# Two more casts on GpSimd and the weight scaling on VectorE in the grouped-query stage of a hybrid block

## The chip, the cores and the metric

The kernel runs on one core of a Trainium2 chip. The metric is the device time of one execution in microseconds. It is measured in three runs, and one more execution is recorded by the profiler. The engines are PE (TensorE matmul), PEld (its weight loads), DVE (VectorE), ACT (ScalarE), POOL (GpSimd) and SP (SyncE, which issues the DMAs). Each runs its own instructions in order and waits for the others by semaphores.

## The reference

One transformer layer mixes three things (a long convolution, grouped-query attention, neighbourhood attention), projects them out, and ends with a gated feed-forward network. The change lies in the grouped-query attention and in the preparation of the output projection's weights:

```
def attend(q, k, v):
    B, Lq, H, hd = q.shape
    kvh = k.shape[2]
    qg = q.reshape(B, Lq, kvh, H // kvh, hd)
    s = jnp.einsum('bqkgd,bskd->bkgqs', qg, k).astype(jnp.float32) * ATTN_SCALE
    p = jax.nn.softmax(s, axis=-1).astype(v.dtype)
    o = jnp.einsum('bkgqs,bskd->bqkgd', p, v)
    return o.reshape(B, Lq, H * hd)

def gqa_latent(q, k, v):      # 8 blocks of 128 queries
    ...
    o = lax.map(lambda qi: attend(qi, k, v), qb)

mix_l = jnp.concatenate([hyo_l, gqa_l, na_l], axis=-1) @ w_out[l]
```

There are 8 query heads, 2 key heads, 64 columns a head, 1024 latent and 256 context keys.

## The kernel before

Float32 products are made from float16 parts: a value is split into a high part (its cast to float16) and a second part (the value less its high part), and PE multiplies the parts.

The grouped-query stage is a list of 160 **steps**. A **group** is one block of 128 queries with one key head: 16 groups (0 to 15) of 10 steps each. Step i of a group treats **tile** i, 128 keys against 4 heads x 128 queries (a 128x512 tile, tiles 0 to 9). For every step the engines do this:

- PE (`step_scores`, `chunk`, `step_weigh`): two 128x512 matmuls for the scores; one 128x512 (or two 128x256) for a later group's row maxima, 13 steps ahead; then nine small matmuls that multiply by the values the probabilities of the tile **four steps earlier** (`LAG` = 4). Tile 8 is thus weighed in step 2 of the next group. In step 8 four more matmuls turn the next group's shifts (`turn_shifts`). The second matmul of step 0 waits for `q2_lo`, the shifts that ScalarE copies.
- ScalarE (`step_probabilities`): two exponentials of the scores, one to float16 (the high part, L2249) and one to float32 (L2252). For tile 4 it makes the float32 one alone. Ahead of tile 4 it copies the finished group's output (`copy_outputs`, L2260), behind tile 8 the shifts (`copy_shifts`, L2241).
- The second part, float32 less high, is made by VectorE (`step_low`, L3022) for tiles 0, 2, 3, 5, 7, 9 and by GpSimd (`low_p2`, L1164) for tiles 1, 4, 6, 8 (`POOL_TILES`). For tile 4 GpSimd first makes the high part by a cast (L1162) and waits for it (`own.wait`).
- VectorE also reduces every chunk of row maxima (L2998).

Beside `low_p2`, GpSimd prepares the output weights `w_out`, 16 tiles of 128x512, one in a group: it scales a tile (`scale_out`, L1134), casts it (`out_hi`, L1138) and makes its second part (`out_lo`, L1143). The last of four second parts raises `wo_split`, and the next 1 MB of weights is loaded then. It also copies queries (`high_queries`, L1152) and finishes the group before (`group_output`, L1170 and L1174). The order on GpSimd is written out by hand. PE, ScalarE and VectorE run groups 2 to 13 in a loop of six iterations of 20 steps, and the others straight; GpSimd's list is straight throughout.

The first groups overlap with the end of the neighbourhood attention and with the last unit of the projected queries (unit `NU - 1`: `hi_parts`, L2149, `turned`, L2157 on ScalarE; `lo_parts_q`, L1201 on GpSimd; turned by PE in L1582). `Pf` are the four float32 tiles from which GpSimd subtracts; two of them lie where that last unit's values were. After group 15 PE turns the mixed output and projects it.

Of the kernel before, what the change touches and what calls it, by code (L numbers as in the profile page):

```python
# [11 lines left out]
ALU = mybir.AluOpType  # L12
# [325 lines left out]
LEAD, LAG, SHIFT_AT, SEND_AT = 13, 4, 8, 4  # L338
CATCH_UP, TURN_AT = (3, 6), 5
RING_P, RING_F = 5, 4  # L340
POOL_TILES, CAST_TILE, LAST_CASTS = (1, 4, 6, 8), 4, (0, 3, 5, 7)
CHUNK_BANK, STEP_BANK, OUT_BANK = (5, 1), (0, 2, 4, 3), (6, 7)


# [3 lines left out]
class Step:  # L348
# [3 lines left out]
    def __init__(self, s, it=0):  # L352
        self.s, self.it = s, it
        self.n, self.g, self.t = s + BODY * it, s // NKT + HKV * it, s // BODY + it
        self.kv, self.i = s // NKT % HKV, s % NKT
        self.bank = STEP_BANK[s % len(STEP_BANK)]
        self.by_pool = self.i in POOL_TILES
        self.cast_by_dve = self.s >= NSTEPS - NKT and self.i in LAST_CASTS
        self.full = (s // NKT * len(POOL_TILES) + sum(i < self.i for i in POOL_TILES)) % RING_F

# [35 lines left out]
def build(nc, io, cst, lay, out):  # L396
    ctx = ExitStack()
    with ctx:
# [8 lines left out]
        def f32(kb, *shape):  # L407

            n = int(np.prod(shape))
            o = int(kb * 256)  # L410
            v = arena[:, o:o + n]
            names = "abcd"[:len(shape)]
            if len(shape) > 1:
                v = v.rearrange(f"p ({' '.join(names)}) -> p {' '.join(names)}",
                                **{c: s for c, s in zip(names, shape)})
            return v
# [102 lines left out]
        natok = f32(Z + 34, NT, HN * HD)  # L519
        mixtok = f32(68, NT, HQ * HD)  # L520

        Pf = [f32(Z + o, 512) for o in (49, 53, 51, 55)]
        Pt = [f16(92 + 2 * i, 2, 512) for i in range(RING_P)]
        q2 = [f16(48 + i, 512) for i in range(2)]
        shifts = f16(102, GROUP * P)
# [152 lines left out]
        left_in = {"S1": sem("left_operand_S1_again_in"), "S4": sem("left_operands_S4_A22_again_in")}  # L678

        left_in["A22"], left_in["S3"] = near_in[1], x_in[1]  # L680
        part_hi, part_lo, part_sum = taps_mm, taps_rdy, rs_rdy
        left_out.append(x_in[0])
        left_first = (0, 0, 0, 16)
# [429 lines left out]
        def _(pool):  # L1113
# [13 lines left out]
            def scale_out(i):  # L1127

                n, k = i // 4, i % 4
                c = chunk_index("wo", n)  # L1130
                r = raw(c, 4, 512)[:, k]
                if k == 0:
                    arrived(pool, c)
                own.step(pool.tensor_scalar(r, r, WS / HS if n < 2 and k < 2 else WS, None, ALU.mult))  # L1134

            def out_hi(i):
                own.wait()
                own.step(pool.tensor_copy(woS[i // 4][:, 0, i % 4], raw(chunk_index("wo", i // 4), 4, 512)[:, i % 4]))  # L1138

            def out_lo(i):  # L1140
                n, k = i // 4, i % 4
                own.wait()
                ins = pool.tensor_tensor(woS[n][:, 1, k], raw(chunk_index("wo", n), 4, 512)[:, k], woS[n][:, 0, k],  # L1143
                                         ALU.subtract)
                if k == 3:
                    ins.then_inc(wo_split, 1)
# [8 lines left out]
            def low_p2(n):  # L1155
                s = Step(n)
                pool.wait_ge(s_exp, NNA + n + 1)
                pt = Pt[n % RING_P]
                if s.i == CAST_TILE:
                    if n >= RING_P:  # L1160
                        pool.wait_ge(o_mm, NNA + n - RING_P + 1)
                    own.step(pool.tensor_copy(pt[:, 0], Pf[s.full]))  # L1162
                    own.wait()
                pool.tensor_tensor(pt[:, 1], Pf[s.full], pt[:, 0], ALU.subtract).then_inc(pt_lo2, 1)  # L1164
# [61 lines left out]
            pool.wait_ge(s_mm, n_scored(NNA - 1))  # L1226
            for g in range(NGROUP):
                i = g + (g > 2)
                if 4 <= g < 12:
                    scale_out(g + 4)  # L1230
                for n, k in enumerate(POOL_TILES):
                    if n == 1 and i < 16:
                        out_hi(i)
                    if n == 3 and i < 16:
                        out_lo(i)
                    if n == 3 and g == 2:
                        out_hi(3)
                        out_lo(3)
                    if g or n:
                        low_p2(NKT * g + k)  # L1240
                    if n == 0 and g + 1 < NGROUP:
                        high_queries(g + 1)
                    if n == 1 and g:
                        group_output(g - 1)
# [69 lines left out]
        def _(pe):  # L1314
# [425 lines left out]
            def step(s):  # L1740
                step_scores(s)
                for c in s.chunks():
                    chunk(c)
                if s.turns_shifts():
                    turn_shifts(s.ahead(NKT - s.i))
                if s.s >= LAG:
                    step_weigh(s.ahead(-LAG))
# [50 lines left out]
            for s in range(3, BODY):  # L1798
                step(Step(s))
                if s == TURN_AT:  # L1800
                    turn_qk(NU - 1)
            with pe.Fori(0, NT - 2) as it:
                for s in range(BODY, 2 * BODY):
                    step(Step(s, it))
            for s in range(NSTEPS - BODY, NSTEPS):
                step(Step(s))

            def turn_mix(i):
# [204 lines left out]
        def _(act):  # L2013
# [229 lines left out]
            def step_probabilities(s):  # L2243

                act.wait_ge(st_mm, s.n + 1)
                if s.i != CAST_TILE and not s.cast_by_dve:
                    if s.s >= RING_P:
                        act.wait_ge(o_mm, NNA + s.n - RING_P + 1)
                    act.activation(Pt[s.s % RING_P][:, 0], PS[:, s.bank], ACT.Exp)  # L2249
                if s.by_pool and s.s >= NKT:  # L2250
                    act.wait_ge(pt_lo2, s.ahead(-NKT).n_low())
                act.activation(Pf[s.full] if s.by_pool else PS[:, s.bank], PS[:, s.bank], ACT.Exp).then_inc(s_exp, 1)  # L2252
# [44 lines left out]
            scaled(Unit(NNA - 2))  # L2297
            copy_p(Unit(NNA - 1))
            step(Step(1))
            scaled(Unit(NNA - 1))  # L2300
            for s in range(2, BODY):
                step(Step(s))
                if s == 3:
                    hi_parts(NU - 1)
                if s == TURN_AT:
                    turned(NU - 1)
            with act.Fori(0, NT - 2) as it:
                for s in range(BODY, 2 * BODY):
                    step(Step(s, it))
            for s in range(NSTEPS - BODY, NSTEPS):  # L2310
                step(Step(s))

            def mix_hi(i):
# [244 lines left out]
        def _(dve):  # L2558
# [465 lines left out]
            def inverse_sums(s):  # L3024
                dve.wait_ge(o_rdy, NNA + s.g + 1)
                dve.reciprocal(rg[:, s.kv], oraw[s.kv][:, :, HD]).then_inc(rcp_rdy, 1)

            def step(s):
                for c in s.chunks():
                    chunk_maximum(c)  # L3030
                if s.s:
                    step_low(s.ahead(-1))
                if s.i == SEND_AT + 1 and s.s >= NKT:
                    inverse_sums(s.ahead(-NKT - SEND_AT - 1))
# [32 lines left out]
                    chunk_maximum(Step(NKT))  # L3067
            for s in range(1, BODY):
                step(Step(s))
            with dve.Fori(0, NT - 2) as it:  # L3070
                for s in range(BODY, 2 * BODY):
                    step(Step(s, it))
            for s in range(NSTEPS - BODY, NSTEPS):
                step(Step(s))
            step_low(Step(NSTEPS - 1))

# [464 lines left out]
```

## Time and profile before

| | |
|---|---|
| median of three runs | 1254.29 us (1253.74 to 1255.94) |
| profiled execution | 1255.55 us, of which its span 1253.8 us |
| PE busy | 1230.2 us |
| VectorE, ScalarE, GpSimd busy | 975.5, 657.1, 400.4 us |
| granted clock of PE, mean | 0.997 |
| grouped-query stage | about 380 to 554 us of the span |

Shares of busy time are means over stages with different limits. Matmul records overlap, since a matmul is drawn to its modelled end while the next has begun. A timeline row has the start, the duration of the merged stretch, the engine, the line, the operation, the tiles with their shapes and the count. In square brackets stands the idle time ahead of it and what ended it.

### The profile page before, as it was taken

How to read it: one execution, taken by the hardware profiler on the slowest of the kernel's cores; microseconds unless marked ns; L12 is line 12 of the kernel's file. 1: busy time of each engine (PE TensorE's matmuls, PEld its weight loads, DVE VectorE, ACT ScalarE, POOL GpSimd, SP SyncE). 2: the span in 40 equal slices, each digit the busy share in tenths (PEclk: the TensorE clock that was granted, in tenths of full speed). 3: DMA queues.
4: the chain of work that ended last, by engine and by line, in shares of the span. 5: the costliest groups of instructions: out<-in, count | busy, mean ns of one | idle time of the engine just before them, and what ended most of it. 6: DMA issues, size and time to landing. Idle time of an engine off the chain costs nothing. (4 is left out here: it accounts for less than half of the span.)

```text
span 1253.8 us, 23367 instructions
## 1 busy us (share of the span) xinstructions
PE 1230.2 (98%) x8052; PEld 667.9 (53%) x8052; DVE 975.5 (78%) x1583; ACT 657.1 (52%) x1244; POOL 400.4 (32%) x381
## 2 busy tenths in 40 slices
PE   8999999999999999999999999999999999999997
PEld 1564656556675666664454555555545554444443
DVE  4879998666778999964479888888888885666586
ACT  2632235556779999973135555555455543412334
POOL 0000000114678999850320344455554430000001
PEclk9999999999999999999999999999999999999999
DMA  9737713244200130121300332322233307997953
GB/s 360 273 105 298 282 55 135 68 103 138 67 33 2 35 130 4 33 85 51 118 34 1 101 101 85 92 77 74 84 92 100 100 28 266 345 343 249 364 192 135
DMA packets 111030, 164.16 MB, mean 131 GB/s; under 512 B 8560, under 2 KB 70000, under 8 KB 109552
## 3 DMA queue, kind: packets, MB, share of 16 engines
q1 hardware_dynamic: 110960, 163.24, 38.2%
q8 instruction: 42, 0.69, 0.2%
q14 instruction: 28, 0.23, 0.1%
HBM read 138.57 MB, written 22.55 MB: 129 GB/s over the span
## 5 line engine op out<-in xcount | busy, mean ns | idle before, releaser
L1316 PE MATMUL PS<-arena 128*128 128x512 f16 (+9 forms) x7452 | 1188.4, 320 | 14.8 <-DMA arena<-in_w_mod 4.4
L1316 PEld LDWEIGHTS PS<-arena 128*128 128x128 f16 (+3 forms) x7452 | 616.7, 100 | 560.5 <-issue 41.6
L3106 DVE SCALAR_TENSOR_TENSOR arena<-arena 128x512 f16<-128x512 f32 x128 | 114.0, 897 | 29.2 <-ACT arena L2350 28.4
L2350 ACT ACTIVATE arena<-arena 128x512 f16<-128x512 f32 x120 | 75.4, 631 | 99.5 <-PE PS L1316 99.5
L2998 DVE TENSOR_REDUCE arena<-PS 128x1 f32<-128x512 f32 (+1 forms) x160 | 106.4, 681 | 9.0 <-PE PS L1316 9.0
L2480 ACT ACTIVATE arena<-arena 128x512 f16<-128x512 f32 x77 | 48.1, 629 | 122.3 <-DVE arena L3327 72.8
L2249 ACT ACTIVATE arena<-PS 128x512 f16<-128x512 f32 x140 | 88.2, 630 | 1.2 <-PE PS L1316 0.7
L1310 POOL TENSOR_TENSOR arena<-arena 128x1 f32<-128x1 f32 x8 | 4.7, 596 | 232.0 <-DVE arena L3481 232.0
L1164 POOL TENSOR_TENSOR arena<-arena 128x512 f16<-128x512 f32 x64 | 73.9, 1156 | 9.4 <-ACT arena L2252 8.1
L3163 DVE TENSOR_TENSOR arena<-PS,arena 128x256 f32<-128x256 f32 (+1 forms) x100 | 55.2, 552 | 24.9 <-PE PS L1316 24.6
L3022 DVE TENSOR_TENSOR arena<-PS,arena 128x512 f16<-128x512 f32 x96 | 65.4, 682 | 4.0 <-ACT PS L2252 3.9
L3342 DVE SCALAR_TENSOR_TENSOR arena<-arena 128x512 f16<-128x512 f32 x77 | 52.3, 686 | 20.0 <-ACT arena L2480 19.9
L1286 POOL TENSOR_TENSOR arena<-arena 128x256 f32<-128x256 f32 x10 | 7.2, 725 | 183.5 <-DMA arena<-in_w_ffn_in 183.5
L2425 ACT CAST arena<-arena 128x512 f16<-128x512 f32 (+1 forms) x77 | 45.2, 613 | 30.4 <-DVE arena L3212 18.7
L2252 ACT ACTIVATE PS<-PS 128x512 f32<-128x512 f32 x96 | 60.4, 632 | 0.0
L3226 DVE TENSOR_TENSOR arena<-arena 128x512 f16<-128x512 f32 (+1 forms) x77 | 60.3, 806 | 0.0
L3327 DVE TENSOR_TENSOR arena<-arena 128x512 f32<-128x512 f32 x44 | 30.2, 690 | 36.4 <-DMA arena<-in_w_ffn_out 31.3
L2395 ACT COPY arena<-PS 128x512 f32<-128x512 f32 x60 | 33.9, 580 | 35.6 <-DVE arena L3226 19.9
L1206 POOL MEMSET arena<- 128x128 f16 x2 | 0.4, 204 | 162.4 <-PE PS L1582 162.4
L3115 DVE SCALAR_TENSOR_TENSOR arena<-arena 128x512 f16<-128x512 f32 (+2 forms) x30 | 41.6, 1414 | 0.0
L2252 ACT ACTIVATE arena<-PS 128x512 f32<-128x512 f32 x64 | 41.3, 645 | 0.0
L2968 DVE CUSTOM_DVE_ANT_0 PS<-PS,arena 128x640 f32<-128x640 f32 x32 | 26.6, 831 | 18.5 <-PE PS L1316 18.5
(221 smaller groups left out, 1297.7 us busy)
## 6 DMA issues: line engine op xcount, KB each, us to landing
arena<-in_w_ffn_out SPq DMA_DIRECT2D x121, 256.0 KB, 5.3
arena<-in_w_mod SPq DMA_DIRECT2D x23, 1024.0 KB, 7.2
arena<-in_w_ffn_in SPq DMA_DIRECT2D x88, 256.0 KB, 3.0
left_operands<-arena SPq DMA_DIRECT2D x43, 256.0 KB, 2.9
arena<-in_w_in SPq DMA_DIRECT2D x9, 1024.0 KB, 5.8
arena<-left_operands SPq DMA_DIRECT2D x3, 2816.0 KB, 13.2
arena<-lay_bias SPq DMA_DIRECT2D x12, 512.0 KB, 3.9
arena<-in_x SPq DMA_DIRECT2D x2, 2048.0 KB, 13.9
```

The source lines that it names most:

```text
L1164: pool.tensor_tensor(pt[:, 1], Pf[s.full], pt[:, 0], ALU.subtract).then_inc(pt_lo2, 1)
L1316: return pe.matmul(out, lhsT, rhs, start=start, stop=stop, skip_group_check=True)
L2249: act.activation(Pt[s.s % RING_P][:, 0], PS[:, s.bank], ACT.Exp)
L2252: act.activation(Pf[s.full] if s.by_pool else PS[:, s.bank], PS[:, s.bank], ACT.Exp).then_inc(s_exp, 1)
L2350: act.activation(block_split(p, b)[:, 0], weight_block(p, b, first), ACT.Copy, scale=WS).then_inc(blk_hi, 1)
L2480: act.activation(foS[q % FO_RING][:, 0], src, ACT.Copy, scale=WS).then_inc(fo_hi, 1)
L2998: dve.tensor_reduce(out, ps, AX, ALU.max).then_inc(s_max, 1)
L3022: dve.tensor_tensor(pt[:, 1], PS[:, s.bank], pt[:, 0], ALU.subtract).then_inc(pt_lo, 1)
L3106: dve.scalar_tensor_tensor(dst[:, 1], src, WS, dst[:, 0], ALU.mult, ALU.subtract).then_inc(blk_lo, 1)
L3163: dve.tensor_tensor(buf, psum, buf, ALU.add).then_inc(fi_sum, 1)
L3226: dve.tensor_tensor(dst[:, 1], f_op[name], dst[:, 0], ALU.subtract).then_inc(fi_lo, 1)
L3342: dve.scalar_tensor_tensor(foS[q % FO_RING][:, 1], src, WS, foS[q % FO_RING][:, 0], ALU.mult, ALU.subtract).then_inc(fo_lo, 1)
```

## The change

- `CAST_TILE` becomes `CAST_TILES` = (4, 8, 6) with `CAST_GROUPS` = groups 3 to 14: in these GpSimd makes the high part of tiles 4, 6 and 8, and ScalarE no float16 exponential for them. In the other groups it stays tile 4 alone.
- `scale_out` for groups 4 to 11 (output weight tiles 8 to 15) moves from GpSimd to VectorE, to the head of step 0. A semaphore (`wo_scaled`) tells GpSimd's `out_hi` that the tile is scaled.
- In group 2 the extra parts of output weight tile 3 move: `out_hi(3)` behind tile 6's second part, `out_lo(3)` behind tile 8's.
- At the start ScalarE runs step 2 ahead of the last unit of the neighbourhood attention, and turns the last query unit behind step 6, not step 5. Two of the `Pf` tiles change places.
- PE, ScalarE and VectorE run all steps straight, without the loop.

```
-POOL_TILES, CAST_TILE, LAST_CASTS = (1, 4, 6, 8), 4, (0, 3, 5, 7)
+POOL_TILES, CAST_TILES, LAST_CASTS = (1, 4, 6, 8), (4, 8, 6), (0, 3, 5, 7)
+CAST_GROUPS = range(3, 15)
...
+        self.cast_by_pool = self.i in CAST_TILES[:None if self.s // NKT in CAST_GROUPS else 1]
...
-        Pf = [f32(Z + o, 512) for o in (49, 53, 51, 55)]
+        Pf = [f32(Z + o, 512) for o in (49, 53, 55, 51)]
...
+        wo_scaled = ms_rdy
...
# GpSimd
-                if s.i == CAST_TILE:
+                if s.cast_by_pool:
                     if n >= RING_P:
                         pool.wait_ge(o_mm, NNA + n - RING_P + 1)
                     own.step(pool.tensor_copy(pt[:, 0], Pf[s.full]))
...
-                if 4 <= g < 12:
-                    scale_out(g + 4)
                 for n, k in enumerate(POOL_TILES):
                     if n == 1 and i < 16:
+                        if i >= 8:
+                            pool.wait_ge(wo_scaled, 3 + i - 8 + 1)
                         out_hi(i)
                     if n == 3 and i < 16:
                         out_lo(i)
-                    if n == 3 and g == 2:
-                        out_hi(3)
-                        out_lo(3)
                     if g or n:
                         low_p2(NKT * g + k)
+                    if n == 2 and g == 2:
+                        out_hi(3)
+                    if n == 3 and g == 2:
+                        out_lo(3)
...
# PE, ScalarE and VectorE alike
-            with pe.Fori(0, NT - 2) as it:
-                for s in range(BODY, 2 * BODY):
-                    step(Step(s, it))
-            for s in range(NSTEPS - BODY, NSTEPS):
+            for s in range(BODY, NSTEPS):
                 step(Step(s))
...
# ScalarE
-                if s.i != CAST_TILE and not s.cast_by_dve:
+                if not s.cast_by_pool and not s.cast_by_dve:
...
             step(Step(1))
+            step(Step(2))
             scaled(Unit(NNA - 1))
-            for s in range(2, BODY):
+            for s in range(3, BODY):
                 step(Step(s))
                 if s == 3:
                     hi_parts(NU - 1)
-                if s == TURN_AT:
+                if s == TURN_AT + 1:
                     turned(NU - 1)
...
# VectorE
+            def scale_out(i):
+
+                n, k = i // 4, i % 4
+                c = chunk_index("wo", n)
+                r = raw(c, 4, 512)[:, k]
+                if k == 0:
+                    arrived(dve, c)
+                dve.tensor_scalar(r, r, WS, None, ALU.mult).then_inc(wo_scaled, 1)
+
             def step(s):
+                if s.i == 0 and 4 <= s.g < 12:
+                    scale_out(s.g + 4)
                 for c in s.chunks():
                     chunk_maximum(c)
```

The order on GpSimd (POOL), first before, from tile 4 of group 3 up to tile 1 of group 4 (L1162 is the cast of a tile, L1164 its second part, L1170 and L1174 the group's output, L1143 a weight tile's second part, L1134 the scaling):

```order
L1162 CAST arena<-arena 128x512 [waits values_weighted,exponentials]
L1164 TENSOR_TENSOR arena<-arena 128x512 [waits pool_steps]
L1170 TENSOR_TENSOR arena<-arena 128x3x64 [waits attention_output]
L1174 TENSOR_TENSOR arena<-arena 128x256 [waits inverse_sum_ready,pool_steps]
L1164 TENSOR_TENSOR arena<-arena 128x512 [waits exponentials]
L1143 TENSOR_TENSOR arena<-arena 128x512 [waits pool_steps]
L1164 TENSOR_TENSOR arena<-arena 128x512 [waits exponentials]
L1134 TENSOR_SCALAR arena<-arena 128x512 [waits raw_in0]
L1164 TENSOR_TENSOR arena<-arena 128x512 [waits exponentials]
```

The same place after the change (the lines are three further down: L1165 the cast, L1167 the second part, L1146 the weight tile's):

```order
L1165 CAST arena<-arena 128x512 [waits values_weighted,exponentials]
L1167 TENSOR_TENSOR arena<-arena 128x512 [waits pool_steps]
L1173 TENSOR_TENSOR arena<-arena 128x3x64 [waits attention_output]
L1177 TENSOR_TENSOR arena<-arena 128x256 [waits inverse_sum_ready,pool_steps]
L1165 CAST arena<-arena 128x512 [waits values_weighted,exponentials]
L1167 TENSOR_TENSOR arena<-arena 128x512 [waits pool_steps]
L1146 TENSOR_TENSOR arena<-arena 128x512 [waits pool_steps]
L1165 CAST arena<-arena 128x512 [waits values_weighted,exponentials]
L1167 TENSOR_TENSOR arena<-arena 128x512 [waits pool_steps]
L1167 TENSOR_TENSOR arena<-arena 128x512 [waits exponentials]
```

Two casts have come in, each ahead of a second part, between the cast of tile 4 and the second part of tile 8; the scaling behind that part has gone.

On VectorE (DVE) after the change, steps 9 of group 3 and 0 to 1 of group 4 (L2997 is a chunk's row maxima, L3021 a second part, L3034 the scaling):

```order
L2997 TENSOR_REDUCE arena<-PS 128x1 [waits scores]
L3034 TENSOR_SCALAR arena<-arena 128x512 [waits raw_in0]
L2997 TENSOR_REDUCE arena<-PS 128x1 [waits scores]
L3021 TENSOR_TENSOR arena<-PS,arena 128x512 [waits exponentials]
L2997 TENSOR_REDUCE arena<-PS 128x1 [waits scores]
```

The scaling stands ahead of step 0's maxima; the other four rows stand in the same order in the kernel before.

## Rows read from the trace of the kernel before

**Rows 1.** The page's first part: busy us (share of span) x instructions.

```profile
PE 1230.2 (98%) x8052; PEld 667.9 (53%) x8052; DVE 975.5 (78%) x1583; ACT 657.1 (52%) x1244; POOL 400.4 (32%) x381
```

**Rows 2.** Two groups, by stretch: length, busy PE, PEld, DVE, ACT, POOL, clock, DMA.

```profile
482.00:504.00 22.00, 21.63 (x265) 14.45 (x264) 20.68 (x38) 21.90 (x45) 20.65 (x24) 1.00 0.09 25
```

**Rows 3.** Timeline of PE, groups 6 and 7: start, us, instruction, idle before.

```profile
447.06 9.13 PE L1316 MATMUL PS<-arena 128*128 128x512 f16 x111 [0.19 <-ACT arena L2241]
...
457.64 10.39 PE L1316 MATMUL PS<-arena 128*128 128x512 f16 x126 [0.18 <-ACT arena L2241]
```

**Rows 4.** PE in the output projection (timeline), and groups by form, 375 to 556.

```profile
557.74 2.75 PE L1316 MATMUL PS<-arena 128*128 128x512 f16 x12
...
L1316 PE MATMUL PS<-arena 128*128 128x512 f16 x331 | 98.3, 379 | 3.9 <-ACT arena L2241 2.0 <-DVE arena L2977 0.8 <-DVE arena L2998 0.5
```

**Rows 5.** Timeline of ACT, group 5, tiles 5 and 6.

```profile
442.21 0.65 ACT L2249 ACTIVATE arena<-PS 128x512 f16<-128x512 f32 x1
442.69 0.67 ACT L2252 ACTIVATE PS<-PS 128x512 f32<-128x512 f32 x1
443.20 0.67 ACT L2249 ACTIVATE arena<-PS 128x512 f16<-128x512 f32 x1
```

**Rows 6.** Timeline of POOL, group 3, tile 4 to the scaling.

```profile
421.16 0.61 POOL L1162 CAST arena<-arena 128x512 f16<-128x512 f32 x1 [1.01 <-ACT arena L2252]
421.85 1.16 POOL L1164 TENSOR_TENSOR arena<-arena 128x512 f16<-128x512 f32 x1
...
426.38 1.15 POOL L1164 TENSOR_TENSOR arena<-arena 128x512 f16<-128x512 f32 x1
427.50 1.50 POOL L1134 TENSOR_SCALAR arena<-arena 128x512 f32<-128x512 f32 x1
```

**Rows 7.** Timelines, end of group 2: POOL's extra parts, then PE.

```profile
415.65 1.16 POOL L1143 TENSOR_TENSOR arena<-arena 128x512 f16<-128x512 f32 x1
416.76 2.27 POOL L1164 TENSOR_TENSOR arena<-arena 128x512 f16<-128x512 f32 x2
...
417.98 18.19 PE L1316 MATMUL PS<-arena 128*128 128x129 f16 x225 [1.00 <-POOL arena L1164]
```

**Rows 8.** Timelines, group 15: POOL, then PE.

```profile
542.88 1.16 POOL L1164 TENSOR_TENSOR arena<-arena 128x512 f16<-128x512 f32 x1
...
544.10 6.32 PE L1316 MATMUL PS<-arena 128*128 128x129 f16 x86 [0.43 <-POOL arena L1164]
```

**Rows 9.** Timeline of ACT, group 3, tiles 2 and 3.

```profile
417.70 0.63 ACT L2252 ACTIVATE PS<-PS 128x512 f32<-128x512 f32 x1
419.06 0.60 ACT L2249 ACTIVATE arena<-PS 128x512 f16<-128x512 f32 x1 [0.73 <-PE PS L1316]
```

**Rows 10.** DMA issues of 405 to 440 us: KB, median us to landing.

```profile
arena<-in_w_out SPq DMA_DIRECT2D x1, 1024.0 KB, 4.9
```

**Rows 11.** Lines L2585, L3097, L1194 (ns min/median/max); then timelines of DVE and POOL.

```profile
L2585 DVE TENSOR_SCALAR arena<-arena x3: 426/427/428, 12.8 to 28.8; 128x512 f32<-128x512 f32 x3
...
L3097 DVE TENSOR_SCALAR arena<-arena x8: 739/1251/1758, 623.9 to 654.6; 128x1024 f32<-128x1024 f32 x8
...
L1194 POOL TENSOR_TENSOR arena<-arena x8: 1268/1271/1276, 291.3 to 382.5; 128x512 f32<-128x512 f32 x8
...
623.95 4.75 DVE L3097 TENSOR_SCALAR arena<-arena 128x1024 f32<-128x1024 f32 x4
...
622.90 3.92 POOL L1263 TENSOR_TENSOR arena<-arena 128x512 f32<-128x512 f32 x2
```

**Rows 12.** Timeline of DVE, step 0 of groups 4 and 6.

```profile
426.62 0.69 DVE L2998 TENSOR_REDUCE arena<-PS 128x1 f32<-128x512 f32 x1 [0.40 <-PE PS L1316]
...
447.70 0.69 DVE L2998 TENSOR_REDUCE arena<-PS 128x1 f32<-128x512 f32 x1 [0.57 <-PE PS L1316]
```

**Rows 13.** Timelines at the start: PE, then ACT.

```profile
387.85 0.62 PE L1582 MATMUL PS<-arena 128*128 128x128 f16 x8 [0.64 <-POOL arena L1201]
...
388.51 1.01 ACT L2157 COPY arena<-PS 128x1024 f16<-128x1024 f16 x1 [0.47 <-PE PS L1582]
```

More of the change, by code:

```diff
@@ L2304, in _ @@
                     hi_parts(NU - 1)
-                if s == TURN_AT:
+                if s == TURN_AT + 1:
                     turned(NU - 1)
[L2307 to L2310, printed above, removed]
+            for s in range(BODY, NSTEPS):
                 step(Step(s))
@@ L3069, in _ @@
                 step(Step(s))
[L3070 to L3073, printed above, removed]
+            for s in range(BODY, NSTEPS):
                 step(Step(s))
```

## The prediction

> **What bounds the kernel now.** I read the busy line first: PE holds 98% of the span [rows 1], so only what PE waits for can be won. In the table by stretches two whole groups of the grouped-query stage show ScalarE at 21.90 of 22.00 us and PE at 21.63 [rows 2]: two engines are full at once, and the timelines say which waits for which. PE has one idle piece in each group, 0.18 to 0.19 us, ended by ScalarE's L2241 (the copy of the shifts, `copy_shifts`), and a group lasts 457.64 - 447.06 = 10.58 us [rows 3]. The wait is longer than it looks. Twelve 128x512 matmuls take 2.75 us and one record lasts 0.38 us [rows 4], so one costs PE (2.75 - 0.38)/11 = 0.215 us, and 0.16 us of a wait hides under the record ahead of it. PE thus loses about 0.35 us in a group, and alone it would need 10.58 - 0.35 = 10.23 us. ScalarE sends an exponential every 0.48 to 0.51 us without a gap [rows 5].
>
> GpSimd is the third engine to look at. In a group it runs without a gap from the cast of tile 4 up to the second part of tile 8, here group 3: 421.16 to 426.38 + 1.15 [rows 6]. In group 2 two extra instructions (the cast and the subtraction of output weight tile 3) put it late, and PE stood still for 1.00 us until that second part was there [rows 7]. At the end it is late again: 542.88 + 1.16 = 544.04, and PE goes on at 544.10 after 0.43 us of idle [rows 8], so a ready part reaches PE in 0.06 us. PE asks for tile 8's parts in step 2 of the next group, and everything behind that matmul in PE's queue (steps 3, 4, ...) waits with it.
>
> **The change part by part.** *Two exponentials fewer on ScalarE in groups 3 to 14.* 2 x 0.49 = 0.98 us of ScalarE a group go, more than the 0.35 us that PE lost to it: the wait for L2241 should go. Taken alone that would give 10.23 us a group. What is late next decides.
>
> *Two casts more on GpSimd in those groups.* They stand ahead of the second parts of tiles 6 and 8, inside the gapless piece. A cast and the wait behind it take 421.85 - 421.16 = 0.69 us [rows 6]. From the cast of tile 4 to the start of tile 8's second part is now 426.38 - 421.16 = 5.22; it becomes 5.22 + 2 x 0.69 = 6.60. With 1.15 for that second part and 0.06 to PE: 7.81 us. The scaling of weights that GpSimd gives up (427.50, 1.50 us) stood behind that second part and shortens nothing in the piece.
>
> When does the piece begin? Tile 4's cast waits for tile 4's exponential, which needs PE's step 4, which stands behind the wait in step 2. Group 3 of before shows this loop with ScalarE waiting for PE and not the other way round, as it will be: PE released at 417.98 [rows 7], ScalarE picks up at 419.06 [rows 9], tile 4's cast starts at 421.16: 3.18 us. One loop, from release to release: 3.18 + 7.81 = 10.99 us. This is above PE's own 10.23 and above today's 10.58, so each cast group becomes 0.41 us longer, with a new PE wait of 10.99 - 10.23 = 0.76 us in step 2 for GpSimd in place of the 0.35 us for ScalarE.
>
> *The extra parts (output weight tile 3) moved in group 2.* The subtraction, 416.76 - 415.65 = 1.11 us, moves from ahead of tile 8's second part to behind it [rows 7]. That part would be ready at 415.65 + 1.16 + 0.06 = 416.87; PE, without its idle 1.00, is there at 416.98. The whole 1.00 us goes, once. ScalarE's idle 0.73 goes with it: its next exponential can start 0.50 after 417.70, at 418.20 in place of 419.06, 0.86 earlier [rows 9], so group 3's cast of tile 4 starts at 420.30 and the first release comes at 428.11. The weight load that waits for this subtraction lands 4.9 us after its issue [rows 10]; issued at about 418.0 it is in by 423, before VectorE wants it (about 426).
>
> *Sum so far.* From 428.11 eleven loops follow up to the release in group 15: 428.11 + 11 x 10.99 = 549.00, against 544.10 now [rows 8]: 4.90 us later. Behind it the work is the same and PE is full, so all of it reaches the end.
>
> *Scaling on VectorE in groups 4 to 11.* Alone, VectorE takes 0.427 us for this form [rows 11]. It stands at the head of step 0, ahead of the maxima that begin at 426.62 in group 4 [rows 12]. VectorE has 0.40 to 0.57 us of idle there, which covers the instruction itself. But GpSimd is then in the middle of its gapless piece, and the two disturb each other: next to GpSimd the 128x1024 form takes 739 to 1758 ns on VectorE, and the two GpSimd sums of 128x512 f32 at that time take 3.92 us together, against 1.27 each where they have no such neighbour [rows 11]. So each of the eight adds between 0 (a collision can't shorten the piece) and 0.69 us (3.92 / 2 = 1.96, less 1.27) to the loop. I take the duration of the VectorE instruction, 0.43 us, since the longer neighbour made the 0.69: 8 x 0.43 = 3.44 us. VectorE itself may be held for the rest of a GpSimd instruction, up to 1.15 us; its maxima are then late, but PE stands in step 2 anyway, which covers it.
>
> [...]
>
> *Loops written out on PE, ScalarE, VectorE.* PE's idle at a step 0 that begins an iteration (447.06) is 0.19 and at one that does not (457.64) 0.18 [rows 3]; six starts at 0.01 us are nothing. I take 0; the straight groups 0 and 1 run like the others.
>
> [...]
>
> *The last unit later on ScalarE.* PE's idle of 0.64 us before its last turn [rows 13] can shrink at best to nothing, a gain of 0.64; against it the copy L2157 (1.01 us, 0.47 of idle ahead of it) now stands behind one more step, and ScalarE may be 0.54 later. I take 0 between these ends.
>
> *Together:* 4.90 + 3.44 = 8.34 us. The profiled execution took 1255.55 us (span 1253.8, 1.75 around it), so 1263.9 for one like it; the median of the three runs is 1.26 lower: 1254.29 + 8.34 = **1262.6 us**.
>
> **The rivals.**
> *GpSimd late, but not disturbed by VectorE.* The collision costs nothing: +4.90, 1259.2 us. For it: the mean durations that showed the disturbance come from larger neighbours and two-input sums. Against: GpSimd has no gap to hide it in.
>
> *PE sets the pace (faster).* If tile 8's second part comes before PE asks for it, groups 4 to 14 lose their wait for ScalarE, 11 x 0.35 = 3.9 us, and group 2 its 1.00: 1249.4 us. It decides this way only if GpSimd's piece is 0.76 us shorter than I add it up, more than one whole cast. For it: GpSimd's busy sum in a group falls (1.50 goes, 1.22 comes), so a count of busy time alone promises this. Against: group 2, where a cast and a subtraction more (0.69 + 1.11 us) in the same piece made PE wait 1.00.
>
> *A draw.* The piece is about 0.4 us shorter than added up, by a ScalarE that reaches tile 4 sooner: loops of 10.58 as now, 1251.8 to 1256.8.
>
> *VectorE becomes the bound (slower still).* If its late maxima, up to 1.15 + 0.43 us less the 0.57 of idle, outlast PE's wait in step 2, up to 0.3 us more in each of eight groups: 1265.
>
> **How the numbers follow.** Main case with the collision 0.50 (1261 to 1264.5), without it 0.24, PE's pace 0.12, a draw 0.09, VectorE as the bound 0.05. The measurement tells 0.2%, about 2.5 us, from no change. Faster by more is PE's pace: 0.12. Within it is the draw: 0.09. Slower is the rest: 0.79. The range takes in all but PE's pace and a tail above: 1252.5 to 1265.5.
>
> **What would show it.** In the profile after, groups 4 to 15 have a PE idle ended by GpSimd's subtraction (L1167 there), each 0.6 us or more in the record; the idle ended by the shift copy is gone; ScalarE's float16 exponentials (L2249 before) are 24 fewer and it shows waits for PE; a group lasts 10.9 to 11.5 us. A GpSimd cast or subtraction beside VectorE's scaling (L3034 there) is 0.4 us longer than its twin in groups 12 to 14, or the gap ahead of it is. PE's 1.00 us idle in group 3 is gone. I am wrong if groups last 10.2 to 10.3 us, or if tile 8's second part ends before PE reaches step 2.

## The result and the profile after

Six runs of the changed kernel have a median of 1259.58 us (1257.88 to 1261.87), against 1254.22 us (1253.71 to 1257.75) for six of the kernel before. The ratio is 1.0041, 95% interval [1.0028, 1.0054]: slower by about 5.1 us. 1262.6 us was forecast, with a range of 1252.5 to 1265.5 and 0.79 for slower.

The two profiled executions reach the grouped-query stage at different times, so lengths are compared here, not start times. "The stage" is the time from the PE row of eighteen 128x64 matmuls just ahead of the attention's last turn to the first twelve 128x512 matmuls of the output projection. In the timeline of PE in the kernel before these rows are:

```profile
383.05 1.24 PE L1316 MATMUL PS<-arena 128*128 128x64 f16 x18 [0.16 <-DVE arena L2977]
...
554.72 2.75 PE L1316 MATMUL PS<-arena 128*128 128x512 f16 x12 [0.33 <-DVE arena L3131]
```

The stage was 554.72 - 383.05 = 171.67 us. The timeline of PE in the changed kernel, from group 2 on:

```profile
384.25 1.25 PE L1320 MATMUL PS<-arena 128*128 128x64 f16 x18 [0.16 <-DVE arena L2976]
...
405.06 10.39 PE L1320 MATMUL PS<-arena 128*128 128x512 f16 x126 [0.21 <-ACT arena L2242]
415.66 13.03 PE L1320 MATMUL PS<-arena 128*128 128x512 f16 x152 [0.21 <-ACT arena L2242]
429.60 10.40 PE L1320 MATMUL PS<-arena 128*128 128x129 f16 x126 [0.91 <-POOL arena L1167]
440.68 10.41 PE L1320 MATMUL PS<-arena 128*128 128x129 f16 x126 [0.69 <-POOL arena L1167]
...
507.21 10.41 PE L1320 MATMUL PS<-arena 128*128 128x129 f16 x126 [0.68 <-POOL arena L1167]
518.11 10.41 PE L1320 MATMUL PS<-arena 128*128 128x129 f16 x126 [0.49 <-POOL arena L1167]
529.00 10.41 PE L1320 MATMUL PS<-arena 128*128 128x129 f16 x126 [0.47 <-POOL arena L1167]
539.89 4.96 PE L1320 MATMUL PS<-arena 128*128 128x129 f16 x61 [0.49 <-POOL arena L1167]
...
550.78 6.01 PE L1320 MATMUL PS<-arena 128*128 128x129 f16 x86 [1.16 <-POOL arena L1167]
...
560.91 2.75 PE L1320 MATMUL PS<-arena 128*128 128x512 f16 x12 [0.33 <-DVE arena L3138]
```

The stage is 560.91 - 384.25 = 176.66 us: 4.99 more, which agrees with the 5.1 us of the ratio. (The two profiled spans are 6.2 us apart; the other 1.20 us lie ahead of the stage, which begins anywhere from 380.2 to 384.6 us in the twelve traces used here.) Three things are to be seen. The wait for the shift copy (L2242, formerly L2241 in [rows 3]) ends with group 3, and so does the 1.00 us of [rows 7]. In its place each of the groups 4 to 15 has a wait in step 2 that GpSimd's second part (L1167) ends. And the releases stand 11.08 to 11.09 us apart while VectorE scales weights (429.60 to 507.21: seven loops in 77.61 us), 10.89 us apart once it has stopped (507.21, 518.11, 529.00, 539.89, 550.78). Before it was 10.58.

The chain of waits shows one loop of each kind: first the one that ends at 507.21, then the next (start, us, what).

```profile
496.13 6.77 PE PS L1320 x87
502.90 0.01 issue
502.90 1.16 POOL arena L1167
504.06 1.11 POOL arena L1146
505.17 0.76 POOL arena L1165
505.93 0.07 issue
506.00 1.17 POOL arena L1167
507.17 0.05 issue
...
513.99 1.16 POOL arena L1167
515.15 1.11 POOL arena L1146
516.27 0.56 POOL arena L1165
516.83 0.07 issue
516.90 1.17 POOL arena L1167
```

The end of each loop is GpSimd without a gap: the second part of tile 6, the weight tile's second part (L1146), one of the two new casts (L1165), the second part of tile 8, and 0.05 us later PE. The rows ahead of it in the chain are PE's; ScalarE's exponentials and the cast of tile 4, by which PE's release reaches GpSimd, run beside them. In GpSimd's timeline the second of the two loops has that cast behind an idle piece that ScalarE ends:

```profile
510.32 0.62 POOL L1165 CAST arena<-arena 128x512 f16<-128x512 f32 x1 [0.94 <-ACT arena L2253]
```

From there GpSimd waits for nothing more until PE is released at 518.11. The two loops differ in one row of the chain, the new cast: 0.76 against 0.56. That is the collision with VectorE, and it costs 0.20 us (the run with the scaling at step 3 tests this). Timelines of GpSimd and VectorE where group 4 ends and group 5 begins show it from both sides:

```profile
437.48 1.16 POOL L1146 TENSOR_TENSOR arena<-arena 128x512 f16<-128x512 f32 x1
438.59 0.81 POOL L1165 CAST arena<-arena 128x512 f16<-128x512 f32 x1
...
437.66 1.26 DVE L3034 TENSOR_SCALAR arena<-arena 128x512 f32<-128x512 f32 x1
```

VectorE's scaling begins while GpSimd subtracts, and ends 0.28 us after that subtraction (438.92 against 438.64): 1.26 us for an instruction that takes 0.427 alone [rows 11]. The subtraction lasts its usual 1.16; the cast behind it takes 0.81 where its twins take 0.61. VectorE is busy for 22.10 of 22.17 us in two of these groups (485.04 to 507.21), with its scaling drawn out like that, but PE's wait in each of them ends with GpSimd's second part and none with VectorE.

### The profile page after: what moved, and what is told of

Same layout as the page of the kernel before. It is cut to its first block, busy times and chain, and to the rows that moved or that the text cites. A ratio compares the mean times of both kernels' runs of the same rounds, so it can differ in the third digit from the quotient of the medians.

```text
span 1260.0 us, 22639 instructions
## 1 busy us (share of the span) xinstructions
PE 1229.3 (98%) x8052; PEld 666.5 (53%) x8052; DVE 982.9 (78%) x1591; ACT 650.4 (52%) x1220; POOL 405.5 (32%) x397
## 4 chain that ended last, share of the span: by engine, by line
PE 77%; DVE 8%; POOL 5%; ACT 4%; DMA 3%; issue 3%; SPq 0%; another core or an unknown queue 0%; POOLq 0%; DVEq 0%; ACTq 0%
PE PS L1320 74%; POOL arena L1167 3%; DMA arena<-in_x 1%; DVE arena L2709 1%; POOL arena L1146 1%; PE PS L1649 1%; PE PS L1586 1%; PE PS L1395 1%; ACT PS L2253 1%; POOL arena L1165 1%; DMA arena<-weight_sum_rows 1%; DVE arena L3434 1%; DMA arena<-in_w_mod 1%; DVE arena L3437 1%; ACT arena L2158 1%
## 5 line engine op out<-in xcount | busy, mean ns | idle before, releaser
L2997 DVE TENSOR_REDUCE arena<-PS 128x1 f32<-128x512 f32 (+1 forms) x160 | 107.1, 681 | 6.1 <-PE PS L1320 6.1
L2250 ACT ACTIVATE arena<-PS 128x512 f16<-128x512 f32 x116 | 70.3, 606 | 14.4 <-PE PS L1320 13.9
L1167 POOL TENSOR_TENSOR arena<-arena 128x512 f16<-128x512 f32 x64 | 73.5, 1158 | 7.1 <-ACT arena L2253 3.9
L3021 DVE TENSOR_TENSOR arena<-PS,arena 128x512 f16<-128x512 f32 x96 | 65.4, 681 | 3.4 <-ACT PS L2253 3.3
L1183 POOL TENSOR_TENSOR arena<-arena 128x2 f32<-128x2 f32 (+1 forms) x18 | 20.3, 1126 | 63.5 <-DVE arena L2850 63.5
```

What stands on the lines that cost most here:

```text
L2997: dve.tensor_reduce(out, ps, AX, ALU.max).then_inc(s_max, 1)
L3021: dve.tensor_tensor(pt[:, 1], PS[:, s.bank], pt[:, 0], ALU.subtract).then_inc(pt_lo, 1)
```

## The experiments

The ratios are to the kernel before, run on the same chip in the same session, with 95% intervals; its median was 1254.39 us in the first session (the four kernels up to the scaling at step 3), 1256.21 in the second (the next four), 1254.00 in the third (the last two). The stage is read from each kernel's own trace, as above.

| kernel | time, us | ratio | stage, us | against 171.67 |
|---|---|---|---|---|
| changed kernel | 1259.58 | 1.0041 [1.0028, 1.0054] | 176.66 | +4.99 |
| no additional casts | 1253.06 | 0.9990 [0.9982, 0.9999] | 170.75 | -0.92 |
| one additional cast | 1250.91 | 0.9973 [0.9962, 0.9984] | 168.59 | -3.08 |
| weight's second part behind tile 8's | 1248.88 | 0.9958 [0.9945, 0.9971] | 166.60 | -5.07 |
| scaling at step 3 | 1256.91 | 1.0027 [1.0016, 1.0038] | 175.01 | +3.34 |
| both of these | 1250.92 | 0.9959 [0.9946, 0.9973] | 167.85 | -3.82 |
| casts in groups 2 to 13 | 1260.91 | 1.0037 [1.0023, 1.0052] | 176.74 | +5.07 |
| the same, ScalarE's loop back | 1262.26 | 1.0048 [1.0033, 1.0063] | 177.79 | +6.12 |
| before, loops written out | 1256.12 | 0.9997 [0.9986, 1.0007] | 171.57 | -0.10 |
| second part behind, old start | 1249.07 | 0.9966 [0.9954, 0.9979] | 166.60 | -5.07 |
| before, extra parts moved | 1253.65 | 0.9998 [0.9989, 1.0007] | 170.75 | -0.92 |

**Theory and rivals.** Theory A: what decides is GpSimd's piece from the cast of tile 4 to the second part of tile 8; the casts lengthen it, and PE waits for its end. Theory B: the other edits (scaling on VectorE, loops written out) make the loss. Theory C: GpSimd's total load does.

**No additional casts.** All the other edits stay.

```
-CAST_GROUPS = range(3, 15)
+CAST_GROUPS = range(0)
```

> The changed kernel with the two extra casts undone in all groups (GpSimd casts tile 4 alone; ScalarE makes the other high parts again); scaling on VectorE, the moved parts and the written-out loops stay. Theory A (the added casts lengthen GpSimd's piece from tile 4's cast to tile 8's second part, and PE waits for it): PE's waits for GpSimd in step 2 go, groups last 10.58 us again because ScalarE's shift copy is late, and the moved parts of group 2 still save 1.0 us: 1253.2 us, 1.0 below before. Theory B (VectorE's scaling or the written-out loops cost the time): the time stays at about 1259.

The timeline of PE:

```profile
413.58 20.98 PE L1320 MATMUL PS<-arena 128*128 128x512 f16 x252 [0.18 <-ACT arena L2242]
434.74 10.39 PE L1320 MATMUL PS<-arena 128*128 128x512 f16 x126 [0.19 <-ACT arena L2242]
```

Two groups in 434.74 - 413.58 = 21.16, that is 10.58 each, with ScalarE's wait back. All other edits together are worth -0.92 us, so B falls.

**One additional cast a group**, that of tile 8.

```
-POOL_TILES, CAST_TILES, LAST_CASTS = (1, 4, 6, 8), (4, 8, 6), (0, 3, 5, 7)
+POOL_TILES, CAST_TILES, LAST_CASTS = (1, 4, 6, 8), (4, 8), (0, 3, 5, 7)
```

> The changed kernel with one extra cast (tile 8; tile 6 goes back to ScalarE). Theory A: the piece is 0.69 us shorter, release to release 10.89 - 0.69 = 10.20 us, which is below PE's own 10.23; with 0.2 us of collision in eight groups 10.4 there. ScalarE has 0.49 us to spare, more than the 0.35 that PE lost. Groups last 10.23 to 10.4 us: 1250 us, faster than before. Theory C (GpSimd's whole load in a group counts): 10.0 us of 10.6 becomes 9.4, also no bound, about 1250. Theory B: 1259.

The timeline of PE:

```profile
425.19 108.56 PE L1320 MATMUL PS<-arena 128*128 128x129 f16 x1321 [0.38 <-POOL arena L1167]
...
539.00 6.02 PE L1320 MATMUL PS<-arena 128*128 128x129 f16 x86 [0.67 <-POOL arena L1167]
```

With one cast PE has an idle piece for the second part only behind the first and the last of these groups, and the kernel is faster than before by 3.1 us in the stage. The groups are not yet at PE's own pace all through: the shift copies stand 10.41 us apart while VectorE scales (442.23, 452.64, 463.06) and 10.23 to 10.24 behind that (504.72, 514.95, 525.19). This agrees with the expected 10.4, a loop with the collision's 0.20 us in it. Which wait makes these groups longer isn't shown: PE has no idle piece in them, and VectorE is as full as PE (51.83 of 52.00 us from 444 to 496). The step from gain to loss lies between one cast and two.

**The weight's second part behind tile 8's.** Both casts stay; one GpSimd instruction a group changes places.

```
-                    if n == 3 and i < 16:
-                        out_lo(i)
                     if g or n:
                         low_p2(NKT * g + k)
+                    if n == 3 and i < 16:
+                        out_lo(i)
```

> The changed kernel with the same instructions, all three casts, and one thing moved: the second part of an output weight tile (1.11 us on GpSimd) stands behind tile 8's second part and not ahead of it. Theory A: the piece is 1.11 us shorter, 10.89 - 1.11 = 9.78 us from release to release, below PE's own 10.23, so PE sets the pace, the waits for GpSimd in step 2 and for the shift copy both go: about 1249 us. Theory C (what counts is how much GpSimd has to do in a group, 9.9 us and more): the same load, so 1258 to 1260 as now.

One stretch of 21 us (length, busy PE, PEld, DVE, ACT, POOL, clock, DMA):

```profile
461.00:482.00 21.00, 21.00 (x256) 14.01 (x255) 20.93 (x40) 20.09 (x41) 19.89 (x26) 1.00 0.54 202
```

Timelines of PE, and of GpSimd in one group:

```profile
415.93 120.13 PE L1320 MATMUL PS<-arena 128*128 128x512 f16 x1473 [0.19 <-ACT arena L2242]
...
467.32 0.62 POOL L1165 CAST arena<-arena 128x512 f16<-128x512 f32 x1
468.02 1.21 POOL L1167 TENSOR_TENSOR arena<-arena 128x512 f16<-128x512 f32 x1
469.19 1.16 POOL L1146 TENSOR_TENSOR arena<-arena 128x512 f16<-128x512 f32 x1
```

GpSimd does the same work, and PE has no idle piece for 120 us. Theory C falls: GpSimd is busy for 19.89 of 21 us, more than in the changed kernel (18.48 in the same stretch), where it waits for the next loop, and the time is 10 us shorter in the stage. In its timeline ScalarE's shift copies stand at 445.62, 455.86 and 466.09, so a group takes 10.23 to 10.24 us. This version beats both kernels.

**Scaling at step 3**, where GpSimd isn't in the piece.

```
-                if s.i == 0 and 4 <= s.g < 12:
+                if s.i == 3 and 4 <= s.g < 12:
```

> The changed kernel with VectorE's scaling moved from the head of step 0 to the head of step 3, where VectorE sits idle about 1 us and GpSimd is outside the piece. Theory A with the collision: GpSimd's cast of tile 8 is no longer lengthened (0.81 to 0.61 us), groups 4 to 11 last 10.89 in place of 11.09 us: 8 x 0.20 = 1.6 us less, 1258.0. Rival (the 0.20 us comes from something else in those groups, for instance the traffic of the weight loads): no change, 1259.6.

Timeline of PE:

```profile
436.23 10.41 PE L1320 MATMUL PS<-arena 128*128 128x129 f16 x126 [0.49 <-POOL arena L1167]
447.12 10.41 PE L1320 MATMUL PS<-arena 128*128 128x129 f16 x126 [0.48 <-POOL arena L1167]
```

The line of the cast (ns min/median/max):

```profile
L1165 POOL CAST arena<-arena x40: 607/612/615, 385.6 to 547.7; 128x512 f16<-128x512 f32 x40
```

All loops now last 10.89 us and no cast is lengthened. The stage is 176.66 - 175.01 = 1.65 us shorter, 8 x 0.20: this is the whole price of the collision. The collision itself is still there. VectorE's scaling takes 0.79 us in place of 0.427, and GpSimd loses its 0.20 us on the copy of queries (0.60 elsewhere), behind the release, where nobody waits for it:

```profile
448.12 0.81 POOL L1155 COPY arena<-arena 64x512 f16<-64x512 f16 x1
```

The idle of about 1 us on VectorE that the expectation named isn't in the changed kernel's trace (22.10 of 22.17 us above); the gain doesn't rest on it.

**Both repairs together.**

> The changed kernel with the weight tile's second part behind tile 8's, and VectorE's scaling at step 3. Theory A (what decides is only GpSimd's piece between tile 4's cast and tile 8's second part): with the second part moved that piece already ends before PE asks for it, so where the scaling stands is worth nothing more: 1248.9 us, as with the second part moved alone, within 0.5. Theory B (the scaling costs in itself, by its neighbours): 1247.3, since the step it is moved to has given 1.65 us before.

The ratio is that of the repair alone, and B's gain didn't come. But A's "worth nothing" isn't quite right either: the stage is 167.85 - 166.60 = 1.25 us longer. Timelines of VectorE and of GpSimd, two groups:

```profile
461.28 0.49 DVE L3034 TENSOR_SCALAR arena<-arena 128x512 f32<-128x512 f32 x1
...
471.51 0.72 DVE L3034 TENSOR_SCALAR arena<-arena 128x512 f32<-128x512 f32 x1
...
470.80 1.16 POOL L1167 TENSOR_TENSOR arena<-arena 128x512 f16<-128x512 f32 x1
471.90 0.81 POOL L1155 COPY arena<-arena 64x512 f16<-64x512 f16 x1
```

In the kernel with the second part behind tile 8's VectorE was already as full as PE (20.93 of 21 us). Here its scaling is held longer by GpSimd's subtraction in every second group, 0.72 against 0.49. The shift copies stand 10.24 and 10.47 us apart in turn (456.41, 466.65, 477.12): the group is longer by the 0.23 us by which the scaling is. Three such groups, and the first one with scaling (1.22 us for it, a group of 10.93 against 10.41 with the repair alone), make up the 1.25. PE shows no idle piece there, so that VectorE's lateness makes these groups longer is argued from the sizes. The difference is 0.1% of the time, which the timed runs can't tell; the traces can.

**ScalarE's loop.** The release comes when the second part is done; ScalarE picked its next tile up 1.08 us later in the kernel before (419.06 - 417.98, [rows 9, 7]) and 0.99 us later in the changed one. In the trace of the kernel before, a register instruction (ALU_OP, 35 ns) that waits for PE begins at 418.98, and the exponential follows 0.08 us later, at 419.06. In the trace of the changed kernel the exponential at 430.59 waits for PE itself. (The views leave register instructions out. From 403 to 540 us the trace of the kernel before has 120 of these on ScalarE that wait for PE, and that of the changed kernel none.) To tell whether that is the 0.09, the casts were put into groups 2 to 13, which the loop can hold, once with ScalarE written out and once with its loop.

```
-CAST_GROUPS = range(3, 15)
+CAST_GROUPS = range(2, 14)
...
# ScalarE, in the second of the two only
-            for s in range(BODY, NSTEPS):
+            with act.Fori(0, NT - 2) as it:
+                for s in range(BODY, 2 * BODY):
+                    step(Step(s, it))
+            for s in range(NSTEPS - BODY, NSTEPS):
                 step(Step(s))
```

> The changed kernel with the additional casts in groups 2 to 13, not 3 to 14, all engines written out: the twin for the next run. Both theories: groups of 11.09 us with the scaling and 10.89 without it, as before; one group more at the front, where GpSimd has output weight tile 3's parts too, one fewer at the end: 1259 to 1260 us.

> The same, casts in groups 2 to 13, but ScalarE runs groups 2 to 13 in its loop again (six iterations of two groups). Theory R (in the loop the semaphore values that ScalarE waits for are worked out in a register by an instruction of its own, and where ScalarE waits for PE this stands between the score's arrival and the exponential): each release-to-release loop is 0.09 us longer, 10.98 where the twin has 10.89, in all some 11 x 0.09 = 1.0 us: 1 us above the twin. Rival J (the jump costs, by fetching): only every second group is longer, by more than 0.09 where it is. Rival N: no difference from the twin; then the 0.08 us by which ScalarE picked up earlier in the changed kernel came from something else.

Timelines of PE and ScalarE, written out:

```profile
517.89 10.41 PE L1320 MATMUL PS<-arena 128*128 128x129 f16 x126 [0.47 <-POOL arena L1167]
528.76 1.41 PE L1320 MATMUL PS<-arena 128*128 128x129 f16 x17 [0.46 <-POOL arena L1167]
...
518.88 0.60 ACT L2250 ACTIVATE arena<-PS 128x512 f16<-128x512 f32 x1 [0.56 <-PE PS L1320]
```

The same with ScalarE's loop:

```profile
519.19 10.41 PE L1320 MATMUL PS<-arena 128*128 128x129 f16 x126 [0.57 <-POOL arena L1167]
530.17 1.18 PE L1320 MATMUL PS<-arena 128*128 128x129 f16 x12 [0.57 <-POOL arena L1167]
...
520.27 0.60 ACT L2250 ACTIVATE arena<-PS 128x512 f16<-128x512 f32 x1 [0.66 <-PE PS L1320]
```

With the loop back the register instruction is back too: one that waits for PE begins at 520.19, and the exponential follows at 520.27. Written out, the exponential at 518.88 waits for PE itself. Over the whole span ScalarE has 512 such instructions with its loop and 248 without. Release to pickup is 0.99 us written out and 1.08 in the loop; the loop from release to release 10.87 and 10.98. The stage is 177.79 - 176.74 = 1.05 us longer, and it is spread over all groups, not over every second one as a jump's price would be: while VectorE scales, every loop lasts 11.16 to 11.18 us where the twin has 11.06 to 11.07. Theory R holds in its place and its size. The timed medians, 1.35 us apart, agree in sign, but their intervals overlap; the reading rests on the traces.

**The kernel before with its three loops written out.**

> The kernel before with nothing but the loops on PE, ScalarE and VectorE written out. Theory R: ScalarE hardly waits there (groups of 10.58 us set by its own busy time), so the register's instruction runs under other work: within 0.5 us of the kernel before, 1254.3. Rival J: a gain at each of six jumps, 1253 or less.

The ratio's interval takes in 1, and the stage is 0.10 us shorter. Where ScalarE has work in hand, the register instructions and the jumps together cost next to nothing: these 0.10 us.

**The start as before**, on top of the repair (last unit and last turn one step earlier again, the two tiles in their old order).

> The changed kernel with the weight tile's second part behind tile 8's, and ScalarE's start as it was before the change (last unit of the neighbourhood attention ahead of step 2, last query unit turned behind step 5, the Pf tiles in their old order). My theory: the start is worth nothing either way, the wait of 0.64 us in front of the last turn comes back and the wait of 0.53 us for the shift copy in group 1 goes: 0 to 0.2 us faster than the same kernel with the new start (stage 166.4 to 166.6 us). Rival: the new start was worth up to the 0.64 us it could give: 0.3 to 0.6 us slower.

Timeline of PE:

```profile
386.43 0.62 PE L1586 MATMUL PS<-arena 128*128 128x128 f16 x8 [0.65 <-POOL arena L1204]
402.40 10.39 PE L1320 MATMUL PS<-arena 128*128 128x512 f16 x126 [0.20 <-ACT arena L2242]
```

The same kernel with the new start, in group 1:

```profile
394.77 10.39 PE L1320 MATMUL PS<-arena 128*128 128x512 f16 x126 [0.53 <-ACT arena L2242]
```

The wait of 0.64 us is back as 0.65, the one of 0.53 in group 1 gone, and the stage 166.60 us with either start: worth nothing. The time agrees (1249.07 us).

**The extra parts alone**, in the kernel before.

```
-                    if n == 3 and g == 2:
-                        out_hi(3)
-                        out_lo(3)
                     if g or n:
                         low_p2(NKT * g + k)
+                    if n == 2 and g == 2:
+                        out_hi(3)
+                    if n == 3 and g == 2:
+                        out_lo(3)
```

> The kernel before with one edit: in group 2 the parts of output weight tile 3 moved, the subtraction behind tile 8's second part. My theory (the 1.00 us of PE's idle is all made by that subtraction and all of it goes): the stage 171.67 - 0.9 = 170.7 to 170.8 us, the time 0.9 us (0.07%) below the kernel before, too little for the timed runs to tell. Rival: part of it only moves, to the next group's second part or to the wait for the weight, and the stage stays above 171.2.

Timelines of PE, groups 3 and 4, and of GpSimd at the end of group 2:

```profile
413.12 20.99 PE L1317 MATMUL PS<-arena 128*128 128x512 f16 x252 [0.17 <-ACT arena L2242]
...
414.40 1.16 POOL L1164 TENSOR_TENSOR arena<-arena 128x512 f16<-128x512 f32 x1
415.52 1.16 POOL L1143 TENSOR_TENSOR arena<-arena 128x512 f16<-128x512 f32 x1
```

The second part (414.40) now precedes the subtraction, PE runs through, and the stage is 0.92 us shorter. The timed runs show no difference, as was to be expected of 0.07%. It is also what the kernel without additional casts gained: its scaling on VectorE, its start and its written-out loops together added nothing to that.

## Why the prediction was right, and where its sizes were off

The direction held, and so did the mechanism that decides it. A later GpSimd makes the loss, and the repair that takes one instruction out of its piece turns +4.99 into -5.07. The sizes of three terms were off. Point by point:

- **What becomes late next.** Right. PE waits for L1167 in groups 4 to 15, 0.47 to 0.91 us in the record and 1.16 in the last. One sign was missed: 0.6 us or more was named for each, and groups 12 to 14 have 0.47 to 0.49, since the loop is shorter than the sum. ScalarE now waits for PE, and issues 116 float16 exponentials in place of 140.
- **The piece.** From the cast of tile 4 to the release 7.81 us was worked out. In the first loop without scaling the cast starts at 510.32 and PE is released at 518.11: 7.79.
- **The loop of 10.99.** It is 10.89. Here a step failed: "Loops written out ... I take 0". I looked for the price of a loop at its jumps on PE, and there indeed nothing is to be seen (-0.10 us in the stage with all of the kernel before written out). It lay in the waits of ScalarE: the pickup of 1.08 us that I took from group 3 held 0.09 us of register work. With ScalarE's loop back a turn lasts 10.98. Over eleven loops the term was 11 x 0.10 = 1.10 us too large.
- **The collision.** The mechanism is right, its size was half: 0.20 us a group, not 0.43. The 0.43 was a choice between the ends of 0 and 0.69. It assumed that GpSimd stands still for as long as VectorE's whole instruction takes. But the subtraction that holds VectorE loses nothing (1.16 us beside the scaling, 1.16 elsewhere), and only the last third of a microsecond of the scaling (438.92 less 438.59) meets the cast behind it. In the traces the GpSimd instruction loses what is left of the scaling when it begins, less some 0.13 us: 0.20, 0.25, 0.33 and 0.42 us left go with losses of 0.07, 0.12, 0.20 and 0.28 (the first two in the kernel with the second part behind, the third in the changed one, the last in the one with both repairs). 8 x 0.23 = 1.84 us too large. VectorE's scaling ends 0.28 to 0.29 us behind the GpSimd instruction it began beside, subtraction or cast, wherever it began 0.15 us or more ahead of that one's end, and over these four pairs what GpSimd loses grows one for one with what is left of the scaling. The error lay in how much was left.
- **VectorE as the bound.** Rightly put low. It is held 0.84 us (a median of 1.264 less 0.427), within the 1.15 that was named, and PE's wait covers that.
- **The extra parts.** 1.00 us was expected, 0.92 is measured. The first release, 428.11 by my sum, comes at 429.60 less the 1.25 us by which group 2 starts later in this trace (405.06 against 403.81), that is 428.35. Most of the 0.24 is the collision in group 4, which came as a weight part of 1.34 in place of 1.16 us.
- **Behind the last release.** "The work is the same and PE is full" was not quite so. From there to the output projection it takes 560.91 - 550.78 = 10.13 us, and 554.72 - 544.10 = 10.62 before. ScalarE stood without a gap there in the kernel before and now waits for PE, so it is ahead. 0.49 us less. The other traces agree: 10.13 and 10.11 us with one additional cast and with the scaling at step 3, where PE waits there too, and 10.62 to 10.64 in the three kernels without additional casts. No run was made for it alone, and that ScalarE's lead is the reason is argued.
- **The start.** 0 was right.

The sum: 8.34 - 1.10 (loop) - 1.84 (collision) - 0.49 (last group) + 0.08 (what is left at the first release and the start) = 4.99 us, the stage's difference.

The measured 1259.58 us lies below the 1261 to 1264.5 of the main case and next to the 1259.2 of the rival "GpSimd late, but not disturbed". That rival isn't what happened: the collision is there in eight groups and costs 1.6 us in all. Its sum had the loop 1.10 and the last group 0.49 us too large, and by chance these two errors (1.59) make up for the collision that it left out.

Of the rivals, "PE sets the pace" had the right price and the wrong condition: its 1249.4 us is what the repaired kernel takes (1248.88), and its 10.23 us a group what the shift copies show there. The argument against it, that the place in GpSimd's piece counts and not its busy time, is what the repair confirms. The loops' jumps have no effect to be seen here: writing out six iterations on three engines changes the stage by -0.10 us, and with ScalarE's loop back all groups are longer alike.

## What to carry to other kernels

Moving work from a full engine to one with a smaller busy sum can lengthen a piece of that engine that another waits for, and helps only as long as the loop through that piece stays below the pace of the engine that is to gain: follow the loop from release to release, add up the instructions on it, and move off it whatever nobody waits for, such as the weight part here. A helper's instruction belongs behind the part that is waited for, and one more in front turned a gain of 3 us into a loss of 5 here. Once the bound had moved to a loop of waits, small latencies on it counted in full in each turn: 0.09 us for a register instruction at a wait, 0.20 us for a held neighbour. While ScalarE was busy they cost next to nothing: 0.10 us of the stage for all loops of the kernel before, and without additional casts the stage is 170.75 us with the scaling on VectorE and with it on GpSimd.

## What the runs showed of the hardware

- A VectorE scaling of 128x512 f32, 0.427 us alone, that began during a GpSimd subtraction, 0.2 us or more ahead of its end, was drawn out (to 1.26 us in the changed kernel) and ended 0.28 to 0.29 us behind that subtraction, which lost nothing (1.16 us). The next GpSimd instruction started 0.33 us ahead of the scaling's end and took 0.20 us more (cast 0.61 to 0.81, copy 0.60 to 0.81). With 0.20 us left of the scaling it took 0.07 more, with 0.42 us 0.28 more. What the loss is worth depends on where the instructions meet: groups of 11.08 to 11.09 us in the changed kernel, where the cast that PE's release depends on loses 0.20 us, and of 10.89 with the scaling at step 3, where the copy, for which nobody waits, loses it.
- On ScalarE the exponential started 1.08 us after PE's release where a register instruction of 35 ns in a loop took the wait, and 0.99 us where the exponential, written out, waited itself.
- With the weight's second part behind tile 8's, PE (21.00 of 21 us) and VectorE (20.93) were full at the same time. With the scaling at step 3 as well, 0.23 us more for it on VectorE went with 0.23 us more for the group.
